# Token rows of the state-space output and the first gate weights: loaded behind the loop over the samples

### What does this kernel compute?

```python
q, k, v, u, ga, gb = jnp.split(h @ lp['w_in'], cuts, axis=-1)
...
past_k = cache_k[l][page_table].reshape(dec_b, past_len, ATT_HEADS, HEAD_DIM)
past_v = cache_v[l][page_table].reshape(dec_b, past_len, ATT_HEADS, HEAD_DIM)
...
att = _stick_breaking(q, k_all, v_all, lp['sb_bias'], n_ctx).reshape(bsz, t, ATT_W)

y_s, h_last = _s5(u, ssm_h0, lp['ssm_a_re'], lp['ssm_a_im'], lp['ssm_log_dt'],
                  lp['ssm_b_re'], lp['ssm_b_im'], lp['ssm_c_re'], lp['ssm_c_im'], lp['ssm_d'])
y_s = jax.nn.gelu(y_s)
y_s = y_s * jax.nn.sigmoid(y_s @ lp['w_glu'] + lp['b_glu'])

merged = jax.nn.sigmoid(ga) * (att @ lp['w_att_br']) + jax.nn.sigmoid(gb) * (y_s @ lp['w_ssm_br'])
```

### What does the change do?

Six transfers change their place in the sync engine's program: the token rows of the state-space output (1024 and 256 KB) and the first four of the eight blocks of gate weights (512 KB each). They were issued between `attend(1)` and the loop over the samples 2 to 7; they are issued between that loop and the last call, `attend(SB)`. All other engines' programs are the same.

```diff
             attend(1)
+            def glu_weights(m):
+                sp.dma_start(gring[m % RING][:], w_glu_d[:, :, m * P:(m + 1) * P]).then_inc(ring_landed[m % RING], 16)
+
+            with sp.Fori(2, SB) as i:
+                attend(i)
             sp.dma_start(ytk[:, 0:2, :], y_tok[0:NP].rearrange("(t p) d -> p t d", p=P)).then_inc(S["ytk_landed"], 16)
             sp.dma_start(ytk[0:SB * ST, 2, :], y_tok[NP:T]).then_inc(S["ytk_landed"], 16)
-
-            def glu_weights(m):
-                sp.dma_start(gring[m % RING][:], w_glu_d[:, :, m * P:(m + 1) * P]).then_inc(ring_landed[m % RING], 16)
-
             for m in range(RING):
                 glu_weights(m)
-            with sp.Fori(2, SB) as i:
-                attend(i)
             attend(SB, front=False)
```

### What did one profiled run look like?

The page is one execution under the profiler, slowest core; times in us unless marked ns, Lnnn a source line. Parts: engine busy times, 40 slices in busy tenths (PEclk is TensorE's granted clock), DMA queues, the critical chain, the costliest instruction groups (busy, mean ns, idle before and its releaser), DMA issues.

```text
span 2333.9 us, 41197 instructions
## 1 busy us (share of the span) xinstructions
PE 2178.5 (93%) x15407; PEld 1970.3 (84%) x15407; DVE 1200.6 (51%) x1760; ACT 734.1 (31%) x933; POOL 314.2 (13%) x601
## 2 busy tenths in 40 slices
PE   5879999999999878889999999999999999999996
PEld 2358888879999655659998799999999999999995
DVE  4743333324282444456654666644665466446676
ACT  1022222222132344443322444323332333233323
POOL 0115454301124311100000001000110010001000
PEclk8679999999999988989999999999999999999999
DMA  9889889996555897637698645446554654465441
GB/s 269 322 279 304 273 267 286 306 290 172 154 159 169 313 347 298 255 115 215 197 271 252 186 113 155 125 137 174 144 146 128 174 145 131 124 178 147 125 125 59
DMA packets 579282, 468.34 MB, mean 201 GB/s; under 512 B 17043, under 2 KB 503411, under 8 KB 578595
## 3 DMA queue, kind: packets, MB, share of 16 engines
q1 hardware_dynamic: 569115, 439.56, 62.3%
q0 software_dynamic: 6800, 19.90, 2.5%
q10 hardware_dynamic: 3264, 7.44, 0.9%
HBM read 440.39 MB, written 26.47 MB: 200 GB/s over the span
## 4 chain that ended last, share of the span: by engine, by line
PE 59%; DVE 3%; ACT 2%; issue 2%; SPq 1%; DMA 0%; DVEq 0%; ACTq 0%
PE bank L1014 17%; PE bank L1016 16%; PE bank L1015 16%; PE bank L1128 2%; PE bank L1193 1%; PE bank L1143 1%; PE bank L1304 1%; PE bank L1280 1%; SPq L593 1%; PE bank L1174 0%; PE bank L1177 0%; PE bank L958 0%; PE bank L919 0%; ACT xT L1584 0%; ACT wH L1371 0%
## 5 line engine op out<-in xcount | busy, mean ns | idle before, releaser
L1014 PE MATMUL bank<-hH,wH 128*128 128x320 f32 x2432 | 763.6, 314 | 8.5 <-DVE wL L1670 6.9
L1015 PE MATMUL bank<-hL,wH 128*128 128x320 f32 x2432 | 755.9, 311 | 0.0
L1016 PE MATMUL bank<-hH,wL 128*128 128x320 f32 x2432 | 755.6, 311 | 0.0
L1665 DVE TENSOR_TENSOR wL<-ring,wH 128x2048 fp32r<-128x2048 f32 (+3 forms) x200 | 381.6, 1908 | 262.8 <-ACT wH L1371 262.8
L1014 PEld LDWEIGHTS bank<-hH,wH 128*128 128x128 f32 x2432 | 461.0, 190 | 47.8 <-issue 34.4
L1015 PEld LDWEIGHTS bank<-hL,wH 128*128 128x128 f32 x2432 | 461.2, 190 | 0.0
L1016 PEld LDWEIGHTS bank<-hH,wL 128*128 128x128 f32 x2432 | 460.6, 189 | 0.0
L1371 ACT ACTIVATE wH<-ring 128x2048 fp32r<-128x2048 f32 (+3 forms) x200 | 321.6, 1608 | 399.7 <-PE bank L1016 399.7
L1670 DVE TENSOR_TENSOR wL<-pring,wH 128x2048 fp32r<-128x2048 f32 x64 | 174.4, 2726 | 353.7 <-ACT wH L1376 353.5
L1014 PE MATMUL bank<-fH,wH 128*128 128x320 f32 x704 | 219.7, 312 | 11.2 <-DVE fL L2213 11.2
L1016 PE MATMUL bank<-fH,wL 128*128 128x320 f32 x704 | 218.9, 311 | 0.0
(11 more groups left out here) (397 smaller groups left out, 2786.9 us busy)
## 6 DMA issues: line engine op xcount, KB each, us to landing
ring<-in_w_up SPq DMA_DIRECT2D x88, 1024.0 KB, 5.7
ring<-in_w_ada SPq DMA_DIRECT2D x80, 1024.0 KB, 10.5
pring<-in_w_in SPq DMA_DIRECT2D x64, 1024.0 KB, 8.0
kpage<-in_cache_k SPq DMA_DIRECT2D x64, 512.0 KB, 5.6
vpage<-in_cache_v SPq DMA_DIRECT2D x64, 512.0 KB, 5.6
ring<-in_w_down SPq DMA_DIRECT2D x32, 768.0 KB, 4.9
ring<-in_w_down SPq DMA_DIRECT2D x32, 640.0 KB, 4.4
ring<-in_w_out SPq DMA_DIRECT2D x16, 1024.0 KB, 7.6
```

Source lines behind the costliest of these rows:

```text
L1014: t.matmul(acc, a[:, k, :], high[:, k, :], start=(k == 0), stop=False)
L1015: t.matmul(acc, a[:, k, :], low[:, k, :], start=False, stop=False)
L1016: last = t.matmul(acc, b[:, k, :], high[:, k, :], start=False, stop=(k == K - 1))
L1665: v.tensor_tensor(wL[cc % 2][:, 0:K, :], ring[cc][:, 0:K, :], wH[cc % 2][:, 0:K, :].bitcast(F32), SUB)\
```

### How long did it take before?

| what | value |
|---|---|
| time, median of 3 | 2348.02 us (2347.23 to 2348.09) |
| the profiled execution's own time | 2335.89 us |
| its span | 2333.9 us |
| TensorE (PE) busy | 2178.5 us, 93% |
| VectorE (DVE) busy | 1200.6 us, 51% |
| ScalarE (ACT) busy | 734.1 us, 31% |
| DMA moved | 468.34 MB, mean 201 GB/s |
| value pages, key pages | 64 each, 512 KB each |
| `gring` loads | 8, 512 KB each |

### Did it help?

The kernel needs nearly the same time, 0.44% less.

| | before | after |
|---|---|---|
| time, median of 18 executions each | 2341.85 us (2334.89 to 2348.69) | 2332.41 us (2323.84 to 2339.33) |
| profiled execution's own time | 2335.89 us | 2325.16 us |
| its span | 2333.9 us | 2323.2 us |
| from the value product of sample 0 to the first gate product | 218.09 us | 206.66 us |

The ratio is 0.9956, with a 95% interval of 0.9943 to 0.9969: faster by 10.3 us, between 7.3 and 13.4 us (the plain difference of the two medians is 9.4 us). The kernel before has a median of 2341.85 us over 18 executions, against 2348.02 us for the three that stood ahead of the prediction; single executions spread over 14 us.

What follows compares the result with a forecast made beforehand. TensorE was taken to set the attention loop's pace except for one 6.42 us wait for a late key page. From 2348.0 us, 8.3 us (that wait plus some 2 us at half clock) was subtracted: 2339.7 us, range 2336.5 to 2343.3 us.

Steps and rivals of the forecast that it cites:

- its mechanism: Behind the second attention call, six transfers ahead delay the next sample's first key page; moving them ends TensorE's 6.42 us idle.
- Which loads made it late: Ahead of that key page, the gate weights alone hold the sync engine from 807.25 for 12.38 us.
- The size of the wait's end: Disturbed sample's period, 37.0 against 28.7 us: 8.3 us back, 6.42 us of wait and some 2 us of half-clock matmuls.
- where the time starts from: Whole kernel: the sum starts from 2348.0 us as the time before the change.
- the size of the gain: Whole kernel: the 8.3 us lies on the path and should reach the end, as TensorE is nearly full behind the stage.
- what sets the pace: Attention loop over eight samples: TensorE sets the pace, except for one idle time of 6.42 us behind the second call.
- What was said of the new place: Between the last key page and the last value pages' wait: 17 us of room for about 13.5 us of issue, nothing paid.
- the strongest way to the other side: At the new place gate weights delay the last value pages by 13.5 us; 5 us lost net, 2353 us; chance slower 0.03.

### Why the prediction missed, though its mechanism held

**The main cause.** The kernel before lost 8.5 us because one key page, the first of sample 2, came late. The prediction said so: the page was late because two loads of token rows and four of gate weights stood ahead of it in the sync engine's program, and moving them behind the loop gives that time back. The wait of TensorE for the page went from 6.42 us to none, and the period from the value product of one sample to that of the next went from 37.00 to 28.54 us. With the same loads gone from that place but a bare wait put there, TensorE again waited 3.00 us, the period was 33.25 us, and by the medians 6.3 of the 10.3 us gained were lost again (0.9983, 0.9969 to 0.9998, against 0.9956, 0.9943 to 0.9969), with nothing else in the queue as the page was issued. And with 2 MB loaded at the old place in long pieces, so that the traffic was there but the page still landed just in time, the period stayed at 27.94 us and 8.0 of the 10.3 us were kept. So the lateness of the page is the cause, and not traffic beside the matmuls.

**Which loads made it late.** The prediction laid most of it on the gate weights. With only the token rows moved away, so that the weights stayed, there was still a wait of 1.44 us and the kernel was 6.6 us faster than before. With only the weights moved, there was no wait and it was 9.8 us faster, as with both (10.3 us). What either group costs is clearer in when the page landed, counted from the start of the value product before it: at 0.5 us with neither group ahead, 5.2 us with the token rows, 7.7 us with the weights, 12.6 us with both, and TensorE comes to it at 6.3 us. So the token rows delayed the page by 4.7 us and the weights by 7.2 us, and the page has 5.8 us of room: the first 5.8 us of the 12.1 us were free and only the rest was paid, as the wait of 6.42 us. The token rows were the smaller part, but no small one.

**The size of the wait's end.** The prediction took 8.3 us: 6.42 us of waiting and some 2 us of matmuls at half clock behind it. The trace gives 37.00 - 28.54 = 8.46 us for this period. The half clock is real: the granted clock was 0.50, which is 1.2 GHz, while TensorE did nothing from 822.00 to 826.80, and the flips, the score product and the flips after them took 1.94, 1.93 and 1.65 us instead of 1.07, 1.08 and 1.09 us, together 2.3 us more. The two levels are those that the Trainium skill gives (page TensorE: Matmul & The Clock Gate, Part 1: The HAM clock gate), and the traces agree.

**The first step that failed: where the time starts from.** The first term of the prediction's sum was the time before. It subtracted 8.3 us from 2348.0 us, the median of three executions that lay within 0.9 us of each other, and came to 2339.7 us with a range of 2336.5 to 2343.3 us. The measured time is 2332.4 us, 7.3 us lower. Over 18 executions the kernel before has a median of 2341.9 us: 6.2 of the 7.3 us are this starting value, and the other 1.1 us is the gain, 9.4 us by the difference of the medians against 8.3 us. Taken as a gain, the stated range ran from 4.7 to 11.5 us, and the measured gain lies within it. A sign of the spread stood beside the three executions: the profiled execution of the same kernel took 2335.89 us, 12 us less and below the whole range forecast for the faster kernel. Three executions that agree closely did not show the spread of 14 us between executions. Part of that spread lies ahead of the change: in six traces of kernels that are the same up to there, the value product of sample 0 starts at 813.94, 814.19, 820.18, 823.62, 824.03 and 824.88 us.

**The second step, smaller: the size of the gain.** The measured gain is 10.3 us, with 7.3 to 13.4 us as its interval, which holds the predicted 8.3 us. In the two traces the gain from the first value product to the first gate product is 218.09 - 206.66 = 11.4 us: 8.46 us in the period that had the wait, 2.5 us in the five behind it, 0.5 us in the last sample. The prediction left the 2.5 us out. TensorE was busy for 2.1 us less in these five periods, with the same matmuls, so most of it is clock. These are three of the five periods of the kernel before, then two of the changed kernel (columns: us, busy us and instructions of PE, PEld, DVE, ACT and POOL, granted clock, DMA share, GB/s):

```profile
850.94:878.92 27.98, 24.64 (x275) 16.92 (x274) 13.40 (x26) 12.68 (x19) 3.83 (x12) 0.94 0.85 320
878.92:908.39 29.47, 26.12 (x275) 17.66 (x274) 13.40 (x26) 12.68 (x19) 3.83 (x12) 0.88 0.80 294
908.39:937.98 29.59, 26.24 (x276) 17.40 (x275) 13.36 (x26) 12.68 (x19) 3.83 (x12) 0.88 0.77 284
```

```profile
870.76:898.64 27.88, 24.53 (x275) 16.99 (x274) 13.40 (x26) 12.68 (x19) 3.85 (x12) 0.94 0.79 299
898.64:927.93 29.29, 25.95 (x275) 17.64 (x274) 13.40 (x26) 12.69 (x19) 3.85 (x12) 0.88 0.80 295
```

At a granted clock of 0.94 a period takes 27.9 to 28.5 us, at 0.88 it takes 29.3 to 29.6 us; the kernel before has two at 0.88, the changed one a single one. Whether the change brings this stays open: the two traces with the gate weights at the old place have 143.6 and 143.7 us for the five periods, the four without them 141.2 to 142.8 us, and each kernel has one trace.

**A smaller misreading: what sets the pace.** The prediction said that TensorE sets the pace of the loop except for this one wait. The loop has others: in every sample TensorE waits 2.65 us and 0.69 us for ScalarE, which copies the turned key pages (`kTp`), and in the changed kernel it is busy for 24.5 to 26.0 us of each period of 27.9 to 29.3 us. The forecast was not hurt by it, because it compared one whole period with the mean of five others that have the same waits.

**What was said of the new place held.** The prediction expected nothing to be paid there for some 13.5 us of issue (it took 11.4 us), and feared as the strongest way to the other side that the weights would hold the sync engine past the wait for the last value pages. They were all issued at 983.81 us, 4.8 us before that wait ended at 988.61 us, and the token rows had landed 11.6 us before their use. The last stretch, from the value product of sample 6 to the first gate product, took 36.90 us instead of 37.37 us.

### What carries over to other kernels?

In a queue that is issued in program order, a load that is wanted late costs nothing by itself but can make the load behind it late, by what it takes beyond that load's room, here 5.8 us: look for the place where the engine already waits for something else and has nothing urgent behind, here 17 us before the last value pages. Price such a move by the period of an undisturbed pass of the same loop, not by the wait alone, since the half clock behind a wait comes on top. Subtract the gain from a starting value whose spread is known; three executions that agree can all lie 6 us off the median.

### What did the runs show of the hardware?

The length of the pieces of a load set both the speed of the transfer and how long the issuing engine was held. A block of 128 columns is 512 bytes of a row of the gate weights. Four loads of 512 KB in pieces of 512 bytes held the sync engine for 8.24 us, and 321 GB/s were moved in 9 us while they passed at a DMA share of 1.16; the same bytes in pieces of 4096 bytes were issued in 1.86 us, with 410 GB/s at a share of 1.03 (other loads are mixed in both times). In the kernel before, the first of these stretches lies ahead of the pieces of the gate weights, the second has the end of the token rows and the first gate weights, the third gate weights alone:

```profile
810.00:814.00 4.00, 3.31 (x53) 2.73 (x55) 2.03 (x5) 1.77 (x3) 0.00 (x0) 1.00 1.03 410
814.00:818.00 4.00, 4.00 (x37) 1.01 (x36) 0.85 (x2) 0.00 (x0) 0.97 (x3) 1.00 1.12 226
818.00:822.00 4.00, 2.38 (x20) 1.80 (x16) 1.14 (x3) 2.48 (x3) 0.00 (x0) 0.94 1.19 291
```

Pieces of 512 bytes run at 291 GB/s, against 410 GB/s, while the DMA engines are busier than before; with the token rows moved away it is 291 GB/s too. The 226 GB/s are not theirs alone: with the token rows at the old place and no gate weights under way, 236 GB/s were moved while the token rows passed, though their pieces are 4096 bytes long. Why the token rows go so slowly was not tried. The Trainium skill (page DMA: Bandwidth & Descriptors, section Specifications) puts the smallest transfer for full rate at 512 bytes; here pieces of just that size did not reach it, and the measurement decides. The same page of the Trainium skill (section Why small descriptors are slow) has a fixed overhead of about 3 cycles of 32 bytes for each packet; an estimate from it for 512 bytes is 16 of 19 cycles, 345 of 410 GB/s, which accounts for about half of the fall to 291 GB/s.

How long the sync engine was held did not tell how late the page was. From the end of the last key page's issue to the issue of the next, it took 1.0 us with neither group between them, 2.1 us with the token rows alone, 9.3 us with the gate weights alone, and 14.5 us with both, 4.1 us more than the two alone would add up to. But the page issued behind the token rows alone took 10.7 us to land, and behind the gate weights, alone or with the token rows, 6.0 and 5.9 us. The landing adds up: 4.7 us and 7.2 us of delay alone, 12.1 us together.
